# A pooling mixer run chunk by chunk, and transposing DMAs issued a tile ahead

## The chip, the cores and the metric

One Trainium2 chip, all 8 cores, one launch. Every core works on its own 33 chunks of 128 positions (half of one of four sequences, with two chunks of overlap); no core waits for another. The metric is device time in microseconds of the slowest core. Engines are named as in the profile: PE is TensorE (PEld its weight loads), DVE is VectorE, ACT is ScalarE, POOL is GpSimd, SP is SyncE. SP and POOL are used here to issue DMAs; what a queue issues, it issues in program order, and an instruction that waits holds those behind it.

## The reference

Four layers on x of shape (4, 8192, 1024). Layers 0 and 2 mix tokens with a gated MLP (A), layers 1 and 3 with pooling (B); each is followed by a SwiGLU (F) of hidden size 2816. Every sub-layer is x + RMSNorm(f(RMSNorm(x))).

```
def mixer_a(h, w_in, ln_g, ln_b, w_s, b_s, w_out):
    u, v = split(gelu(h @ w_in))                 # 2048 each
    v = layernorm(v)                             # then, in chunks of 128 positions and 8 groups:
    sv = einsum('gts,bnsgd->bntgd', tril(w_s), v) + b_s
    return (u * sv) @ w_out
def mixer_b(h, w_in, w_grp, scale, w_out):
    p = h @ w_in                                 # 1024
    pooled = trailing mean over 2, 4, 8, 16 positions, by group of 256 channels, minus p
    return ((pooled @ w_grp per group) * scale) @ w_out
def swiglu(h): return (silu(h @ w_gate) * (h @ w_up)) @ w_down
```

## The kernel before, in words

A core runs eight passes over its 33 chunks: A, F, B, F, A, F, B, F. A pass has nine tiles, six of four chunks and then three of three. All weights of a pass stay in SBUF, as bf16; they are float32 in HBM and are cast by the loads, which POOL issues (wload, 1024 KB each as they land): GU 0 to 10 and DN 0 to 5 for F, WV, WU, WO for A, WBO, PM, WBI for B. The regions of the passes overlap, so a load for the next pass waits until the last reader of its place is done: GU 2 to 5 lie over WV and WU, GU 0 and 1 over BIAS and WSM, GU 10 and DN 0 to 2 over WO, DN 3 and 4 over V; GU 6 lies over PM, GU 7 and 8 over WBI, GU 9 and 10 over W2. A load can also be tied to an earlier instruction (`after`).

The residual x lives in HBM as xs between passes. At the end of a chunk's work `post` takes its output from a pair of PSUM banks: ACT squares it with a sum (the square itself goes to the chunk's HB buffer, one of two, as junk), DVE forms the reciprocal root, writes TMP (L516), adds to XR (L518), and SP stores xs. One post later `finish` writes the normed input of the next pass to the same HB buffer (L424), SP stores it as hs and loads a further XR (L314). Each post ends with `hstep`, which issues one transposing DMA (L471) from hs into H, the transposed input of a tile; H has two buffers. `hload(t + 2)` queues a tile's transposes when a tile's H is read out, and `hall` at the start of a tile issues what is left of its own. After the last chunk of a pass, outputs are `deferred` into the next pass's first tile, and loads wait in `todo`, one popped after every second step (jn) of a SwiGLU tile.

In F a tile runs 22 steps (jn) of 16 matmuls against GU, then the DN products chunk by chunk. In A a tile runs v products by chunk, interleaved with the output products of the tile before, then 16 u products with the gating (sp). In the first tile of all, no post has been: the input norms (`pre0`) come from x_in by way of XR or XP. In B a tile runs the input products of all its chunks (p_work, 16 matmuls each), then four pooling groups (pool_work), and the output products of the tile before are placed between by a sum of weights. W2, the product of the group weights and the output weights, is formed on the chip after the first tile's input products (setup_w2). PSUM is taken in turn, eight banks, by ones (`single`) or by twos (`pair`).

All matmuls stand at L317 and all ACT instructions at L325, as they go through helpers, so tiles tell them apart: W,PL is B's output product, WBI,H its input product, PM,P the pooling, WBO,WGT the forming of W2.

Of the kernel before, what the change touches and what calls it, by code (L numbers as in the profile page):

```python
# [14 lines left out]
KC = 8  # L15
T = 512
# [178 lines left out]
def build_nc():  # L195
# [95 lines left out]
    WSA = [Buf("WSA%d" % i, b, 1024, F32) for i, b in enumerate((114688 + 3 * 4096, 10240))]  # L291
# [87 lines left out]

    cnt = {"xp": len(first.chunks), "xr": 0, "pre": 0, "post": 0}  # L380
# [38 lines left out]
    def square(src, keys, junk, s, col):  # L419
        act(junk.v(), src, AF.Square, keys, junk.k() + (("st", s),), scale=0.5, accum=ST[s].v(col, 1))  # L420
# [10 lines left out]
    def pre0():  # L431

        q = cnt["pre"]
        if q >= len(pre_list):
            return None
        cnt["pre"] = q + 1
        t, c = pre_list[q]
        ci = t.chunks.index(c)
        xb = XR[q] if t is first else XP[q % 2]
        hb = HB[hbuf()]  # L440
        s = stat()
        square(xb.v(), xb.k(), hb, s, 0)
        rstd(s, 1)
        normed(xb, GP0, hb, s, 0)
        o_, keys = hcols(t, ci)
        if t is first:
            b = single()
            pb = bank(b).bitcast(BF16)
            for k in range(KC):
                p_, i_ = pb[:, k * 128:(k + 1) * 128], hb.v(k * 128, 128)  # L450
                S.add("pe", lambda e, p_=p_, i_=i_: e.transpose(p_, i_, IDN.v()), hb.k(k * 128, 128) + IDN.k(), kb(b))
            return act(o_, pb.rearrange("p (k t) -> p k t", k=KC), AF.Copy, kb(b), keys)
        S.add("sp", lambda e: e.dma_start_transpose(out=o_, in_=hb.v()), hb.k(), keys,
              dsem=sem("tr%d_%d" % (t.idx % 2, ci)))
        xp_load()
# [3 lines left out]
    def hload(i):  # L459

        if i < len(tiles) and tiles[i].pidx > 0:
            for ci in range(len(tiles[i].chunks)):
                hq.append((tiles[i], ci))

    def hstep():
        if not hq:
            return
        t, ci = hq.pop(0)
        o_, keys = hcols(t, ci)
        in_ = hs[t.chunks[ci]]  # L470
        S.add("sp", lambda e: e.dma_start_transpose(out=o_, in_=in_), (("hs", t.chunks[ci]),), keys,  # L471
              dsem=sem("hl%d_%d" % (t.idx % 2, ci)))

    def hall(t):
        while hq and hq[0][0] is t:
            hstep()
# [103 lines left out]
    last = {"pe": None}  # L580
# [17 lines left out]
    def tile_f(t):  # L598
        l, n, h = t.layer, t.n, t.h
        np_ = next_pass(t) if t.last else None  # L600
        order = list(range(NJ))
        if t.i == 0 and passes[t.pidx - 1][0] == "B":
            order = [8, 9, 10, 11, 16, 17, 14, 15, 12, 13] + list(range(0, 8)) + list(range(18, NJ))
        elif t.i == 0:
            order = list(range(4, 8)) + list(range(0, 4)) + list(range(8, NJ))
# [88 lines left out]
    def tile_a(t, prev):  # L694
        j, n, h = t.layer // 2, t.n, t.h
# [4 lines left out]
        if t.i == 0:  # L700
            setup_ws(j)
# [74 lines left out]
        for fc in range(16):  # L776
# [58 lines left out]
    def out_b(t, ci):  # L835
        pl = PL[t.i % 2]
        return project(lambda k: pl.v(k * T + ci * 128, 128), lambda k: pl.k(k * T + ci * 128, 128), KC,
                       lambda k, hf: W2.v(k * D + hf * 512, 512), lambda k, hf: W2.k(k * D + hf * 512, 512))

    def tile_b(t, prev):  # L840
        j, h, pl = t.layer // 2, t.h, PL[t.i % 2]
        nch = len(t.chunks)
        np_ = next_pass(t)
        npl = len(prev.chunks) if prev is not None else 0
# [3 lines left out]
        wl = [lambda a, q=q: ld_gu(np_[1], q, a) for q in range(6)]  # L848
        wl += [lambda a, q=q: ld_dn(np_[1], q, a) for q in range(6)]

        def p_work(ci):
            c = t.chunks[ci]
# [6 lines left out]
            if ci == 0 and prev is None:  # L859
                flush()  # L860
            if ci < nch - 1:
                return
            hload(t.idx + 2)
            if t.i == 0:
# [3 lines left out]
            if t.last:
                for q in (8, 7):
                    ld_gu(np_[1], q)  # L870

        def pool_work(g):
            b = pair()
            for hf in range(2):
                fc = g * 2 + hf
                for li, c in enumerate(t.chunks):
                    pm = 1024 if c == 0 else 0
                    o_ = bank(b + hf)[:, li * 128:(li + 1) * 128]
                    pc, pp = P[c % NP], P[(c - 1) % NP]
                    mm(o_, pc.v(fc * 128, 128), PM.v(pm + g * 128, 128), True, c == 0,  # L880
                       pc.k(fc * 128, 128) + PM.k(), kb(b + hf))
                    if c > 0:
                        mm(o_, pp.v(fc * 128, 128), PM.v(512 + g * 128, 128), False, True,
                           pp.k(fc * 128, 128) + PM.k(), kb(b + hf))
            o3 = pl.v(g * 2 * T, 2 * T).rearrange("p (f t) -> p f t", f=2)[:, :, 0:nch * 128]
            i3 = bank(b, 1024).rearrange("p (f t) -> p f t", f=2)[:, :, 0:nch * 128]
            act(o3, i3, AF.Copy, kb(b, 2), pl.k(g * 2 * T, nch * 128) + pl.k(g * 2 * T + T, nch * 128))

        steps = [(2.0, p_work, ci) for ci in range(nch)] + [(nch / 4.0, pool_work, g) for g in range(4)]
        total = sum(w for w, _, _ in steps)  # L890
        at, done = 0.0, 0
        for w, fn, a in steps:
            fn(a)
            at += w
            while done < npl and at >= (done + 1) * total / npl - 0.6:
                post(out_b(prev, done))
                done += 1
        if not t.last:
            return
        ld_gu(np_[1], 6)  # L900

        def last_out(ci):
            post(out_b(t, ci))
            if ci == nch - 1:
                for q in range(9, 11):
                    ld_gu(np_[1], q)
        for ci in range(nch):
            deferred.append(lambda ci=ci: last_out(ci))
# [6 lines left out]
    dma("pool", "idn", IDN.v(), ident_d, (), IDN.k())  # L915
    ld_v(0, 0)
    dve(lambda e: e.memset(ONE.v(), 1.0), (), ONE.k())
    for ci in range(len(first.chunks)):
        op = pre0()
        if ci < 3:  # L920
            ld_v(0, 1 + ci, [op])
    ld_ws(0)
    dma("sp", "gv", GV.v(), gvec_d, (), GV.k())
    ld_bs(0)
    for _ in range(2):
        xp_load()
    load_gain(GPRE, "gpre", gain_row(1, False))
    load_gain(GPOST, "gpost", gain_row(0, True))
    for t in tiles:
# [5 lines left out]
        else:  # L935
            tile_b(t, prev)
# [95 lines left out]
```

How the kernel before makes its waits and increments, by code:

```python
        def run(eng_name, eng):  # L129
            seen = {}
            for op in ops[eng_name]:
                need = {}
                for d in op.deps:
                    if d.dsem is not None:
                        sem, val = d.dsem, d.dval
                    else:
                        sem, val = engsem[d.eng], d.sigidx
                    k = id(sem)
                    if k not in need or need[k][1] < val:
                        need[k] = (sem, val)
                for k, (sem, val) in need.items():
                    if seen.get(k, 0) < val:
                        eng.wait_ge(sem, val)
                        seen[k] = val
                inst = op.fn(eng)
                if op.dsem is not None:
                    inst.then_inc(op.dsem, 16)
                elif op.sig:
                    inst.then_inc(engsem[eng_name], 1)
# [18 lines left out]
            @block.sync  # L168
            def _(e):
                run("sp", e)
                for sem, cnt in self.dma_count.items():
                    e.wait_ge(sem, cnt)
```

## Time and profile before

| | |
|---|---|
| median of 3 runs | 6134.85 us (6126.59 to 6888.05) |
| profiled execution | 6151.16 us, span 6149.6 us (core 6; the cores lie between 6087.8 and 6149.6) |
| busy, share of the span | PE 94%, PEld 45%, DVE 39%, ACT 27%, POOL 1% |
| chain that ended last | PE 86%, DMA 6%, DVE 3%, SP queue 2%, issue 2%, ACT 1% |
| mean granted TensorE clock, core 6 | 0.976 |
| DMA share, whole span | SP's queue 26.5%, POOL's queue 10.2% |

The busy shares are averages over eight unlike passes. The passes follow each other at about 805, 1802, 2143, 3112, 3862, 4847 and 5186 us. A wait is put down to whatever came last by the profile; idle time of an engine other than the one that sets the end costs nothing.

### The profile page before, as it was taken

Reading aid. Unit: us, or ns where it says so; the run is one execution under the profiler, and the core shown is the slowest. Engines: PE = TensorE matmul, PEld = TensorE weight load, DVE = VectorE, ACT = ScalarE, POOL = GpSimd, SP = SyncE. Lnnn points to the kernel's source line nnn. Section 1 sums busy time; section 2 is a strip of 40 time slices with the busy share of each in tenths; the row PEclk is TensorE's granted clock in tenths of the full one; section 3 lists DMA queues with packets and bytes.
Section 4 is the critical chain, followed back from the end, with each engine's and each line's share of the span. In section 5 each row is a group of like instructions: output and inputs, shape, how many; then the busy total and the mean of one; then the engine's idle time right before and its main releaser. Section 6 shows DMA issues by size and latency. Waiting matters only on the chain.

```text
span 6149.6 us, 81340 instructions; the slowest of 8 cores (6087.8 to 6149.6 us)
## 1 busy us (share of the span) xinstructions
PE 5805.4 (94%) x29316; PEld 2796.3 (45%) x29316; DVE 2399.8 (39%) x5109; ACT 1636.1 (27%) x2950; POOL 54.9 (1%) x107
## 2 busy tenths in 40 slices
PE   6999979999998799999989998799999987999999
PEld 3444434444554344445534444344445543444455
DVE  4666622323334432332335655132232344222222
ACT  3444411211224321111234443121121343111111
POOL 0000000000000000000000000000000000000000
PEclk9999989999999899999999999899999998999999
DMA  8342392211248831211362224821121587212110
GB/s 154 98 110 81 82 138 64 77 42 52 61 112 201 199 98 42 63 59 45 88 115 73 78 79 87 119 86 47 47 76 47 135 214 175 60 49 55 33 59 28
DMA packets 406859, 542.38 MB, mean 88 GB/s; under 512 B 289472, under 2 KB 289728, under 8 KB 393920
## 3 DMA queue, kind: packets, MB, share of 16 engines
q1 hardware_dynamic: 391632, 433.58, 26.5%
q0 software_dynamic: 14832, 103.59, 10.2%
q8 instruction: 241, 3.95, 0.3%
q14 instruction: 154, 1.26, 0.1%
HBM read 373.53 MB, written 198.97 MB: 93 GB/s over the span
## 4 chain that ended last, share of the span: by engine, by line
PE 86%; DMA 6%; DVE 3%; SPq 2%; issue 2%; ACT 1%; DVEq 0%; ACTq 0%; POOLq 0%
PE ps L317 86%; DMA H<-hs 3%; DMA DN<-w_dn 1%; DMA hs<-HB 1%; SPq L471 1%; ACT HB L325 1%; SPq L314 1%; DVE TMP L516 1%; DVE HB L424 1%; DVE XR L518 0%; DMA XR<-x_in 0%; DVE ST L416 0%; DVEq L143 0%; DVE ST L415 0%; DVE ST L414 0%
## 5 line engine op out<-in xcount | busy, mean ns | idle before, releaser
L317 PE MATMUL ps<-H,GU 128*128 128x512 bf16 (+1 forms) x12672 | 2527.0, 362 | 88.9 <-DMA H<-hs 88.9
L317 PEld LDWEIGHTS ps<-H,GU 128*128 128x128 bf16 x12672 | 1241.9, 98 | 1367.5 <-issue 102.7
L317 PE MATMUL ps<-DN,G 128*128 128x512 bf16 x5808 | 1272.2, 381 | 41.3 <-DMA DN<-w_dn 41.3
L617 DVE TENSOR_TENSOR G<-ps,SG 128x512 bf16<-128x512 f32 (+1 forms) x792 | 511.7, 646 | 1678.9 <-PE ps L317 1601.0
L325 ACT ACTIVATE SG<-ps 128x512 f32<-128x512 f32 (+1 forms) x792 | 444.2, 561 | 1940.5 <-PE ps L317 1547.0
L317 PEld LDWEIGHTS ps<-DN,G 128*128 128x128 bf16 x5808 | 569.8, 98 | 736.8 <-issue 60.1
L325 ACT ACTIVATE HB<-ps 128x1024 bf16<-128x1024 f32 x264 | 270.4, 1024 | 1736.9 <-PE ps L317 1592.0
L406 DVE TENSOR_SCALAR ST<-ST 128x2 f32<-128x2 f32 (+1 forms) x340 | 54.9, 161 | 1534.6 <-ACT HB L325 1534.4
L317 PE MATMUL ps<-H,WU 128*128 128x512 bf16 (+1 forms) x2304 | 501.7, 366 | 23.1 <-ACT U L325 23.1
L317 PE MATMUL ps<-WV,H 128*128 128x512 bf16 x2112 | 469.5, 381 | 25.5 <-DVE BIAS L653 25.3
L317 PE MATMUL ps<-WO,U 128*128 128x512 bf16 x2112 | 466.3, 379 | 0.0
L516 DVE SCALAR_TENSOR_TENSOR TMP<-ps,ST,GPOST 128x1024 f32<-128x1024 f32 x264 | 338.8, 1283 | 31.2 <-DVE ST L416 3.1
L518 DVE TENSOR_TENSOR XR<-TMP,XR 128x1024 f32<-128x1024 f32 x264 | 323.3, 1225 | 46.2 <-DVE TMP L516 45.8
L317 PEld LDWEIGHTS ps<-WV,H 128*128 128x128 bf16 x2112 | 206.7, 98 | 273.8 <-issue 30.8
L317 PEld LDWEIGHTS ps<-WO,U 128*128 128x128 bf16 x2112 | 206.6, 98 | 249.2
L317 PEld LDWEIGHTS ps<-H,WU 128*128 128x128 bf16 x2304 | 218.7, 99 | 219.8 <-issue 32.7
L317 PE MATMUL ps<-W,PL 128*128 128x512 bf16 x1056 | 268.9, 413 | 45.5 <-DVE TMP L516 45.5
L424 DVE SCALAR_TENSOR_TENSOR HB<-XR,ST,GPRE 128x1024 bf16<-128x1024 f32 x231 | 295.4, 1279 | 5.2 <-DVE ST L416 0.9
L325 ACT ACTIVATE HB<-XR 128x1024 bf16<-128x1024 f32 x235 | 248.1, 1056 | 110.2 <-DMA hs<-HB 42.7
L317 PE MATMUL ps<-WBI,H 128*128 128x512 bf16 x1056 | 240.3, 383 | 22.5 <-DMA H<-hs 15.2
L325 ACT ACTIVATE U<-ps 128x512 bf16<-128x512 f32 (+1 forms) x288 | 155.1, 559 | 257.1 <-PE ps L317 257.1
L325 ACT ACTIVATE V<-ps 128x512 bf16<-128x512 f32 x264 | 156.6, 594 | 236.7 <-PE ps L317 236.5
(61 smaller groups left out, 1994.1 us busy)
## 6 DMA issues: line engine op xcount, KB each, us to landing
xs<-XR SPq DMA_DIRECT2D x231, 512.0 KB, 2.8
XR<-xs SPq DMA_DIRECT2D x231, 512.0 KB, 4.3
hs<-HB SPq DMA_DIRECT2D x231, 256.0 KB, 2.4
GU<-w_gu POOLq DMA_DIRECT2D x44, 1024.0 KB, 12.9
DN<-w_dn POOLq DMA_DIRECT2D x20, 1024.0 KB, 27.9
XR<-x_in SPq DMA_DIRECT2D x33, 512.0 KB, 5.0
y_out<-XR SPq DMA_DIRECT2D x33, 512.0 KB, 3.2
XP<-x_in SPq DMA_DIRECT2D x29, 512.0 KB, 4.9
```

The costliest lines, as they stand in the source:

```text
L314: S.add(q, lambda e: e.dma_start(out=out, in_=in_), reads, writes, dsem=sem(name), after=after)
L317: return S.add("pe", lambda e: e.matmul(out, lhsT=lhsT, rhs=rhs, start=start, stop=stop), reads, writes)
L325: return S.add("act", lambda e: e.activation(out=out, in_=in_, func=func, **kw), reads, writes)
L406: dve(lambda e: e.tensor_scalar(out=x, in0=b.v(0, w), scalar1=EPS * 256.0, scalar2=None, op0=ALU.add), ks, ks)
L424: dve(lambda e: e.scalar_tensor_tensor(out=hb.v(), in0=xb.v(), scalar=r, in1=gain.v(), op0=ALU.mult, op1=ALU.mult), xb.k() + gain.k() + (( ...
L471: S.add("sp", lambda e: e.dma_start_transpose(out=o_, in_=in_), (("hs", t.chunks[ci]),), keys, dsem=sem("hl%d_%d" % (t.idx % 2, ci)))
L516: dve(lambda e: e.scalar_tensor_tensor(out=TMP.v(), in0=pv, scalar=r, in1=GPOST.v(), op0=ALU.mult, op1=ALU.mult), kb(b, 2) + GPOST.k() + ( ...
L518: dve(lambda e: e.tensor_tensor(out=xb.v(), in0=TMP.v(), in1=xb.v(), op=ALU.add), TMP.k() + xb.k(), xb.k())
L617: dve(lambda e, o_=o_, a_=a_, s_=s_: e.tensor_tensor(out=o_, in0=a_, in1=s_, op=ALU.mult), kb(b + 1) + SG.k(0, n), G.k(j * T, n))
```

## The change

The pooling tile runs chunk by chunk: input product of a chunk, output product of the chunk before, pooling of the chunk; P and PL are rings of three chunk buffers. W2 is formed at the second chunk. One output product is deferred into the next pass, not three. The twelve weight loads that the pass issues for the next one (GU 0 to 5, DN 0 to 5) are tied to single chunks, and GU 6 to 10 are issued one by one in the first SwiGLU tile after the pass, which therefore runs its steps in natural order. `hload(i)` first issues what is left for tile i - 1, and `hstep` issues a second transpose if it is for the very next tile. After a gMLP pass DN 3 and 4 are loaded with GU 7 and 9, and DN 5 before DN 1 and 2. In the very first tile the norms and transposes of the four chunks alternate with the first column of v products, and the next tile's norms move into the u products. The diff, cut:

```diff
-    PL = [Buf("PL%d" % i, GREG + i * 8192, 4096, BF16) for i in range(2)]
-    NP = 5
-    P = [Buf("P%d" % i, GREG + 16384 + i * 2048, 1024, BF16) for i in range(NP)]
+    NP = 3
+    PL = [Buf("PL%d" % i, GREG + 12288 + i * 2048, 1024, BF16) for i in range(NP)]
+    P = [Buf("P%d" % i, GREG + 12288 + (NP + i) * 2048, 1024, BF16) for i in range(NP)]
...
-    WSA = [Buf("WSA%d" % i, b, 1024, F32) for i, b in enumerate((114688 + 3 * 4096, 10240))]
+    WSA = [Buf("WSA%d" % i, b, 1024, F32) for i, b in enumerate((GREG + 16384, 10240))]
...
     def hload(i):
+        if i - 1 < len(tiles):
+            hall(tiles[i - 1])
...
-    def hstep():
-        if not hq:
-            return
+    def hone():
         t, ci = hq.pop(0)
...
+    def hstep():
+        if hq:
+            hone()
+        if hq and hq[0][0].idx <= last["t"] + 1:
+            hone()
...
         order = list(range(NJ))
-        if t.i == 0 and passes[t.pidx - 1][0] == "B":
-            order = [8, 9, 10, 11, 16, 17, 14, 15, 12, 13] + list(range(0, 8)) + list(range(18, NJ))
-        elif t.i == 0:
+        if t.i == 0 and passes[t.pidx - 1][0] == "A":
             order = list(range(4, 8)) + list(range(0, 4)) + list(range(8, NJ))
...
         if t.idx == 0:
+            hb = [pre0()[1]]
             for vb in range(4):
                 for ci in range(nch):
+                    if vb == 0:
+                        hb.append(pre0()[1]) if ci + 1 < nch else None
+                        op = tr0(ci, hb[ci])
+                        if ci < 3:
+                            ld_v(0, 1 + ci, [op])
                     op = v_block(ci, vb)
...
+                if vb == 0:
+                    first_loads()
+                    setup_ws(j)
                 ld_u(0, vb, [op])
             setup_bias(j)
-            for _ in range(npre):
-                pre0()
             ln_v(0, nch)
...
-                    for q in range(3, 4):
-                        ld_u(j, q, [op])
+                    ld_u(j, 3, [op])
+                    hall(tiles[t.idx + 1])
...
+            if t.idx == 0 and fc in (2, 5, 8, 11):
+                pre0()
...
-        for q in range(6, 11):
-            todo.append(lambda a, q=q: ld_gu(np_[1], q, a))
-        for q in range(6):
+        todo.extend([lambda a: ld_gu(np_[1], 6, a), lambda a: (ld_gu(np_[1], 7, a), ld_dn(np_[1], 3, a)),
+                     lambda a: ld_gu(np_[1], 8, a), lambda a: (ld_gu(np_[1], 9, a), ld_dn(np_[1], 4, a))])
+        todo.append(lambda a: ld_gu(np_[1], 10, a))
+        for q in (0, 5, 1, 2):
             todo.append(lambda a, q=q: ld_dn(np_[1], q, a))
...
+        for ci, c in enumerate(t.chunks):
             b = pair()
             for k in range(KC):
                 for hf in range(2):
                     mm(bank(b + hf), h.v(k * T + ci * 128, 128), WBI.v(k * D + hf * 512, 512), k == 0, k == KC - 1,
                        h.k(k * T + ci * 128, 128) + WBI.k(k * D + hf * 512, 512), kb(b + hf))
             op = act(P[c % NP].v(), bank(b, 1024), AF.Copy, kb(b, 2), P[c % NP].k())
+            if ci == len(t.chunks) - 1:
+                hload(t.idx + 2)
+            if c == 0:
                 flush()
+            elif c == 1:
                 setup_w2()
+            if c > 0:
+                post(out_b(c - 1))
+            if wl and c % 5 in (2, 4):
+                wl.pop(0)([op])
             b = pair()
+            pm = 1024 if c == 0 else 0
+            pc, pp = P[c % NP], P[(c - 1) % NP]
+            for fc in range(8):
+                g = fc // 2
+                o_ = ps[:, b * 512 + fc * 128:b * 512 + (fc + 1) * 128]
+                mm(o_, pc.v(fc * 128, 128), PM.v(pm + g * 128, 128), True, c == 0,
+                   pc.k(fc * 128, 128) + PM.k(), kb(b + fc // 4))
+                if c > 0:
+                    mm(o_, pp.v(fc * 128, 128), PM.v(512 + g * 128, 128), False, True,
+                       pp.k(fc * 128, 128) + PM.k(), kb(b + fc // 4))
+            act(PL[c % NP].v(), bank(b, 1024), AF.Copy, kb(b, 2), PL[c % NP].k())
         if not t.last:
             return
...
+        deferred.append(lambda c=c: post(out_b(c)))
+        todo.append(lambda a: None)
+        for q in range(6, 11):
+            todo.append(lambda a, q=q: ld_gu(np_[1], q, a))
```

## Rows read from the trace of the kernel before

**Rows 1.** PE's waits, whole span: releaser, us in total, times, longest.
```profile
PE ps L317 <- DMA H<-hs: 104.1, 13, 36.2
PE ps L317 <- DVE TMP L516: 74.1, 20, 7.2
PE ps L317 <- DMA DN<-w_dn: 41.3, 11, 19.5
PE ps L451 <- DVE HB L424: 32.5, 4, 12.9
PE ps L317 <- DVE BIAS L653: 25.3, 1, 25.3
...
PE ps L317 <- ACT P L325: 14.3, 12, 2.5
...
PE ps L317 <- DVE V L686: 4.9, 4, 3.6
```

**Rows 2.** Timeline of PE: start us, us, work, [idle before <-releaser].
```profile
88.65 3.57 PE L317 MATMUL ps<-H,WU 128*128 128x512 bf16 x8 [9.22 <-ACT U L325]
...
805.02 9.46 PE L317 MATMUL ps<-H,GU 128*128 128x512 bf16 x32 [23.23 <-DMA H<-hs]
...
3862.38 9.94 PE L317 MATMUL ps<-H,GU 128*128 128x512 bf16 x32 [36.18 <-DMA H<-hs]
```

**Rows 3.** Timeline of PE, start of the first pooling pass.
```profile
1802.72 13.98 PE L317 MATMUL ps<-WBI,H 128*128 128x512 bf16 x64
1816.53 7.07 PE L317 MATMUL ps<-WBO,WGT 128*128 128x512 bf16 x32
1823.44 3.29 PE L317 MATMUL ps<-PM,P 128*128 128x128 bf16 x56
```

**Rows 4.** Timeline of SP's queue: start us, us to issue, transposing DMAs.
```profile
775.76 13.75 SPq L471 DMA_TRANSPOSE H<-hs  x1
...
1803.06 1.24 SPq L471 DMA_TRANSPOSE H<-hs  x1
...
1853.65 11.43 SPq L471 DMA_TRANSPOSE H<-hs  x1
...
3819.77 29.39 SPq L471 DMA_TRANSPOSE H<-hs  x1
```

**Rows 5.** Windows, both pooling passes: us, busy by engine, PEclk, DMA share, GB/s.
```profile
1802.00:2143.00 341.00, 276.59 (x1566) 136.14 (x1564) 162.33 (x358) 138.27 (x197) 7.93 (x15) 0.92 0.85 193
4847.00:5186.00 339.00, 274.19 (x1564) 135.51 (x1563) 162.66 (x357) 138.28 (x197) 7.93 (x15) 0.92 0.83 194
```

**Rows 6.** Chain, one post in the first pooling pass: start us, us, work.
```profile
1887.35 1.12 ACT HB L325 x2
...
1888.61 1.16 ACT HB L325 x2
...
1892.03 1.29 DVE TMP L516
...
1894.71 1.21 DVE HB L424
```

**Rows 7.** DMA queues, 1802 to 2143 us: packets, MB, share of 16 engines.
```profile
q1 hardware_dynamic: 48505, 50.25, 58.1%
q0 software_dynamic: 2160, 15.21, 26.2%
```

**Rows 8.** DMA queues in a quiet stretch, 2300 to 2900 us.
```profile
q1 hardware_dynamic: 27648, 30.94, 17.0%
```

**Rows 9.** Timeline of POOL's queue, loads of GU 0 and 1.
```profile
788.25 1.06 POOL L314 DMA_DIRECT2D GU<-w_gu  x2 [11.35 <-DVE MSA L767]
...
3832.70 1.06 POOL L314 DMA_DIRECT2D GU<-w_gu  x2 [11.39 <-DVE MSA L767]
```

**Rows 10.** DMA issues of the page, GU loads: KB, median us to landing.
```profile
GU<-w_gu POOLq DMA_DIRECT2D x44, 1024.0 KB, 12.9
```

**Rows 11.** DMA issues, 1852 to 1853 us: KB, us to landing.
```profile
hs<-HB SPq DMA_DIRECT2D x1, 256.0 KB, 16.5
```

More of the change, by code:

```diff
@@ L378, in load_gain @@
         dma("sp", name, buf.v(), gains[r].partition_broadcast(128), (), buf.k())
+    last = {"pe": None, "t": 0}
     cnt = {"xp": len(first.chunks), "xr": 0, "pre": 0, "post": 0}
@@ L419, in square @@
     def square(src, keys, junk, s, col):
-        act(junk.v(), src, AF.Square, keys, junk.k() + (("st", s),), scale=0.5, accum=ST[s].v(col, 1))
+        return act(junk.v(), src, AF.Square, keys, junk.k() + (("st", s),), scale=0.5, accum=ST[s].v(col, 1))
     def normed(xb, gain, hb, s, col):
@@ L433, in pre0 @@
         q = cnt["pre"]
-        if q >= len(pre_list):
-            return None
         cnt["pre"] = q + 1
         t, c = pre_list[q]
-        ci = t.chunks.index(c)
         xb = XR[q] if t is first else XP[q % 2]
@@ L441, in pre0, with tr0 @@
         s = stat()
-        square(xb.v(), xb.k(), hb, s, 0)
+        op = square(xb.v(), xb.k(), hb, s, 0)
         rstd(s, 1)
         normed(xb, GP0, hb, s, 0)
[L445 to L455, printed above, removed]
+        if t is not first:
+            o_, keys = hcols(t, t.chunks.index(c))
+            S.add("sp", lambda e: e.dma_start_transpose(out=o_, in_=hb.v()), hb.k(), keys,
+                  dsem=sem("tr%d_%d" % (t.idx % 2, t.chunks.index(c))))
+            xp_load()
+        return op, hb
+    def tr0(ci, hb):
+        o_, keys = hcols(first, ci)
+        b = single()
+        pb = bank(b).bitcast(BF16)
+        for k in range(KC):
+            p_, i_ = pb[:, k * 128:(k + 1) * 128], hb.v(k * 128, 128)
+            S.add("pe", lambda e, p_=p_, i_=i_: e.transpose(p_, i_, IDN.v()), hb.k(k * 128, 128) + IDN.k(), kb(b))
+        return act(o_, pb.rearrange("p (k t) -> p k t", k=KC), AF.Copy, kb(b), keys)
     hq = []
     def hload(i):
+        if i - 1 < len(tiles):
+            hall(tiles[i - 1])
         if i < len(tiles) and tiles[i].pidx > 0:
@@ L472, in hstep @@
               dsem=sem("hl%d_%d" % (t.idx % 2, ci)))
+    def hstep():
[3 more added lines that the diff above has]
+            hone()
     def hall(t):
         while hq and hq[0][0] is t:
-            hstep()
+            hone()
     pending = []
@@ L577, in next_pass @@
         return passes[t.pidx + 1] if t.pidx + 1 < npass else None
-    last = {"pe": None}
     def project(lhs, lkeys, nk, rhs, rkeys):
@@ L598, in tile_f @@
     def tile_f(t):
+        last["t"] = t.idx
         l, n, h = t.layer, t.n, t.h
@@ L694, in tile_a @@
     def tile_a(t, prev):
+        last["t"] = t.idx
         j, n, h = t.layer // 2, t.n, t.h
@@ L699, in tile_a @@
         hall(t)
-        if t.i == 0:
+        if t.i == 0 and t.idx:
             setup_ws(j)
@@ L833, in setup_w2, with out_b, tile_b @@
                 dve(lambda e, o_=o_, i_=i_: e.tensor_copy(out=o_, in_=i_), kb(b, 2), W2.k(d * D, D))
-    def out_b(t, ci):
-        pl = PL[t.i % 2]
-        return project(lambda k: pl.v(k * T + ci * 128, 128), lambda k: pl.k(k * T + ci * 128, 128), KC,
+    def out_b(c):
+        pl = PL[c % NP]
+        return project(lambda k: pl.v(k * 128, 128), lambda k: pl.k(k * 128, 128), KC,
                        lambda k, hf: W2.v(k * D + hf * 512, 512), lambda k, hf: W2.k(k * D + hf * 512, 512))
-    def tile_b(t, prev):
-        j, h, pl = t.layer // 2, t.h, PL[t.i % 2]
-        nch = len(t.chunks)
+    def tile_b(t):
+        last["t"] = t.idx
+        j, h = t.layer // 2, t.h
         np_ = next_pass(t)
-        npl = len(prev.chunks) if prev is not None else 0
         hall(t)
@@ L847, in tile_b @@
             setup_g(j)
[L848 to L852, printed above, removed]
+            wl.extend([lambda a, q=q: ld_gu(np_[1], q, a) for q in range(6)])
+            wl.extend([lambda a, q=q: ld_dn(np_[1], q, a) for q in range(6)])
+        for ci, c in enumerate(t.chunks):
             b = pair()
@@ L858, in p_work @@
             op = act(P[c % NP].v(), bank(b, 1024), AF.Copy, kb(b, 2), P[c % NP].k())
-            if ci == 0 and prev is None:
+            if ci == len(t.chunks) - 1:
+                hload(t.idx + 2)
+            if c == 0:
                 flush()
[L861 to L864, printed above, removed]
+            elif c == 1:
                 setup_w2()
-            for f in wl[2 * (t.i - 1):2 * t.i] if t.i else ():
-                f([op])
@@ L868, in p_work @@
[L868 to L872, printed above, removed]
-            b = pair()
[L874 to L897, printed above, removed]
+            if c > 0:
+                post(out_b(c - 1))
+            if wl and c % 5 in (2, 4):
+                wl.pop(0)([op])
@@ L898, in tile_b @@
+            act(PL[c % NP].v(), bank(b, 1024), AF.Copy, kb(b, 2), PL[c % NP].k())
         if not t.last:
             return
[L900 to L908, printed above, removed]
+        deferred.append(lambda c=c: post(out_b(c)))
+        todo.append(lambda a: None)
+        for q in range(6, 11):
+            todo.append(lambda a, q=q: ld_gu(np_[1], q, a))
@@ L911, in build_nc, with first_loads @@
+    wl = []
+    def first_loads():
+        ld_ws(0)
+        dma("sp", "gv", GV.v(), gvec_d, (), GV.k())
+        ld_bs(0)
+        for _ in range(2):
+            xp_load()
+        load_gain(GPRE, "gpre", gain_row(1, False))
+        load_gain(GPOST, "gpost", gain_row(0, True))
     xr_load()
@@ L915, in build_nc @@
     dma("pool", "idn", IDN.v(), ident_d, (), IDN.k())
+    dve(lambda e: e.memset(ONE.v(), 1.0), (), ONE.k())
     ld_v(0, 0)
[L917 to L928, printed above, removed]
     for t in tiles:
@@ L935, in build_nc @@
         else:
-            tile_b(t, prev)
+            tile_b(t)
     flush()
```

## The prediction

> **What bounds the kernel now.** TensorE does: the page counts PE busy for 94% of the span and 86% of the chain that ended last. The rest, some 340 us, is what can be won, so the next view is PE's waits [rows 1]. Read them by stage: first-tile waits (HB, one of the ACT U, V), waits for H and DN where a gMLP pass gives way to a SwiGLU pass, one wait for BIAS, and a family (TMP, P, some of H) that belongs to the pooling passes. The timeline shows the three large ones outside the pooling passes [rows 2]. There the first 32 matmuls after the gap take 9.5 to 9.9 us, where 64 at full speed take 14.0 [rows 3], so a gap costs some 2.5 us more than its length.
>
> Next comes SP, whose queue is in order. A transposing DMA takes 1.24 us to issue alone, but 11 to 29 us while weight loads of the POOL queue are in flight [rows 4]. The first and the last of those rows are the fourth chunk of a SwiGLU pass's first tile, issued when that tile begins: they are the H gaps of 23.2 and 36.2 us.
>
> **The change, part by part.** The sum is made against the profiled execution's own 6151.2 us (span 6149.6).
>
> *Pooling passes.* Each lasts about 340 us [rows 5]. What PE must do in one: 33 input products and 32 output products of 16 matmuls at 14.0/4 = 3.5 us, 33 x 16 - 8 = 520 pooling matmuls at 3.3/56, or 30.6 us, and 7.1 for the fused weights [rows 3]; 265 us. So 75 us a pass is waiting and slow clock (0.92 granted [rows 5]). The old order put posts wherever a weight sum allowed, and PE ran into PSUM pairs still held: 74.1 us for TMP, 14.3 for P [rows 1]. In the new order every chunk is p, output product of the chunk before, pooling: 3.5 + 3.5 + 0.9 = 7.9 us, three pairs. An output pair is asked for again by the pooling of the next chunk, 7.9 us after its product ended; it is free when TMP has been written, 1893.32 - 1887.35 = 6.0 us after [rows 6]. P is copied behind the output product, PL behind the next p. DVE's post chain ends 8.6 us after the product, of which the first 2.4 are ACT's, so DVE needs 6.2 of 7.9. The PSUM and copy waits should go; next late is the DMA.
>
> In the pooling pass the DMA engines are busy 0.85 of 341 us at 193 GB/s [rows 5], 198 us for SP's queue and 89 for POOL's [rows 7]. POOL's 15.21 MB are 14.5 loads, so 6.15 us each. Three loads (GU 6, 7, 8) move into the next pass, where DMA is little used, and one post's transfers come in: 287 - 18 + 5 = 274 us. At the price of a quiet stretch (17.0% of 600 us for 30.94 MB at 1.57 MB a chunk, thus 19.7 chunks and 5.2 us a chunk [rows 8]) it would be 33 x 5.2 + 11.5 x 6.15 = 242. So the new pass has PE and DMA near each other: 265 against 242 to 274. Lower end 265; upper end 274/0.85 = 322, if DMA can be kept no busier than before. I take 290, nearer the floor, because the loads come singly and a blocked transpose now holds SP for some 6 us of a 7.9 us period and not 11. Each pass gains 50, and as one output product is deferred into the next pass and not three, 7 us there: (50 + 7) + (49 + 7) = **-113** (-49 to -163).
>
> By the Trainium skill (HBM Reference, Specifications) a core has about 358 GB/s; at that rate 341 us x 193 GB/s = 65.8 MB would take an estimated 184 us, DMA would not bind, and the pooling term would be -163, which is the first rival below. No run yet shows 358 GB/s in this kernel; the busy share of 0.85 at 193 speaks against it.
>
> *gMLP to SwiGLU, H.* Two transposes a post, so the first SwiGLU tile's four are issued by the second post of the last gMLP tile, ahead of the cluster of GU loads. SP's later work there (xs, hs, XR) slides back by one issue of 1.24 us [rows 4], covered by the rest of the tile. With H there, GU is late next: the tile starts with GU 2 and 3, and wants GU 0 two groups (14.0 us) later, at 805.0 - 23.2 + 14.0 = 795.8 and 3862.4 - 36.2 + 14.0 = 3840.2. GU 0 is issued at 788.3 and 3832.7, when the last gating reads are done [rows 9], and a load lands 12.9 us after issue [rows 10]: 801.2 and 3845.6, so 5.4 us of wait each. 23.2 + 36.2 - 11 + 2 x 2.5 = **-53** (-20 if GU 0 takes as long as the longest blockage, 29 us [rows 4]; -64 if it costs nothing).
>
> *DN.* The waits add up to 41.3 us [rows 1]. The last DN load is issued at the end of step 17 and not 21, some 14 us sooner, and DN 3 and 4, whose room is free early, go in between. But total bytes are the same and PE arrives 23 to 36 us earlier. Half of it: **-21** (0 to -41).
>
> *Start.* The second tile's norms leave the ACT queue ahead of the U products and are spread over them: the 9.2 us gap [rows 2] and the 4.9 for V [rows 1] go. The third XP load stands on SP behind the first one's norm and transpose; if it lands late, ACT holds the U products back again, with the eight PSUM banks as slack, and up to the 9.2 us returns. Alternating norms and v blocks can move three blocks (3 x 1.75 us) into the waits for HB (32.5 in all [rows 1]); but the copy of chunk 0 now stands behind the square of chunk 1 on ACT, and the next norms behind the gelus, so I take 1 us (-5 to +3). The first loads on SP keep their order, as nothing of SP lies between; on POOL, WV 1 to 3 wait for copies that come some 5 us later, hidden behind the first column of blocks. Sum **-15** (-5 to -18).
>
> *At nothing:* the BIAS wait (25.3 us [rows 1]): BSB's load still stands on SP behind three posts' transposes and the WU loads. GU 6 to 10 after a pooling pass: issued eight steps ahead of use (28 us); the cover is a DMA queue with nothing else of POOL's in it; if a load took over 28 us, each could cost the excess. The earlier fused weights are the same 32 matmuls.
>
> Sum: -113 - 53 - 21 - 15 = -202, so 5949 for the profiled execution. That one lies 16 us above the median of 6134.85; half of this I put to its own DN waits, which go anyway: **5940**.
>
> **The rivals.** *Pooling passes at PE's floor.* DMA overlaps perfectly: 50 us less, 5890. For: PE's and DMA's needs are both under 275. Against: 0.85 busy already.
>
> *DMA paces the pooling passes.* They take 322: 64 us more, 6004. For: the two queues' 287 us [rows 7]. Against: loads no longer paired.
>
> *The entry to SwiGLU gives back what it saves.* H lands early, but GU 0 or DN, whose bytes are the same and whose need is earlier, are waited for instead, or the transposes are held up by GU 2's load anyway: 74 us more, 6014. For: the 29 us blockage [rows 4] shows how slow the queues are there. Against: the pieces are asked for earlier.
>
> *Slower: the hs store paces ACT.* Two HB buffers alternate; a post's square overwrites the buffer whose store was issued two posts earlier. That store is issued 8.6 us after its product ended, the square comes 15.8 after it: 7.2 us to land. One store with two loads in flight took 16.5 [rows 11], 9.3 too late. If each of 12 loads a pass catches two stores, a pass is 265 + 12 x 18.6 = 488: +396, 6336. It is slower once a pass exceeds 449. With one store caught at each load it would be 377, 6114 in all. Against: single loads.
>
> **How the numbers follow.** Forecast 0.48; floor 0.15; DMA pace 0.14; give-back 0.13; both of these (6078) 0.07; hs 0.03. A change of 2% (123 us) is about what this measurement tells from none: faster lies below 6012, slower above 6258. The forecast, the floor, over half of the DMA pace and under half of the give-back are faster: 0.77; hs slower: 0.03; 0.20 between. The range 5875 to 6050 leaves out the lowest of the floor case, both losses together and hs.
>
> **What would show it.** In the changed profile: TMP and P nearly gone from PE's waits; pooling passes of 290 us, DMA share 0.95 in them; transposes of the first SwiGLU tile issued 1 to 2 us each, before the GU cluster; a wait of some 5 us for GU there; DN halved; BIAS still 25; no PE gap near 88 us. I am wrong if hs stores land over 7 us through most of a pooling pass, or if DN waits grow by what H loses.

## The result, and the profile after

The changed kernel is faster: the ratio of its time to that of the kernel before is 0.9767, 95 % interval [0.9738, 0.9796], some 143 us less. The plain medians of four executions each, 6545 us after and 6343 before, say nothing of this, as in most of them the cores of one die run at a lower granted clock: such executions are left out of every ratio here, and where the profiled one is of that kind (the changed kernel, e4, e5) only cores 4 to 7, the other die, are read. The ratio compares 5983, 5985 and 5995 us against 6127 and 6135. The forecast was 5940 (0.968), its range of 5875 to 6050 holds all three.

Core 6 is read here, which is the core of the rows of before: span 5987.4 us against 6149.6, thus 162 less. First its windows, roughly by pass (us; busy by engine; PEclk, DMA share, GB/s): gMLP, SwiGLU, pooling, SwiGLU, and further down the second pooling pass. The fourth window ends some 42 us inside the gMLP pass that follows.

```profile
0.00:770.00 770.00, 704.25 (x3667) 344.44 (x3732) 471.77 (x1127) 336.11 (x665) 9.45 (x21) 0.98 0.43 110
770.00:1754.00 984.00, 962.36 (x4638) 461.93 (x4713) 312.75 (x622) 188.06 (x337) 9.53 (x18) 0.99 0.36 76
1754.00:2051.00 297.00, 267.98 (x1566) 134.79 (x1596) 172.08 (x380) 141.64 (x202) 6.36 (x12) 0.97 0.90 219
2051.00:3060.00 1009.00, 972.40 (x4677) 466.20 (x4751) 313.99 (x634) 203.19 (x371) 6.89 (x13) 0.98 0.34 73
...
4700.00:5012.00 312.00, 266.10 (x1564) 134.28 (x1592) 173.00 (x379) 141.56 (x202) 6.36 (x12) 0.96 0.91 208
```

The pooling passes [rows 5] are 44 and 27 us shorter, at a clock of 0.97 and 0.96 and a DMA share of 0.90 and 0.91. TensorE's waits over the whole span of core 6 (total, times, longest) stand against [rows 1]:

```profile
PE ps L317 <- ACT PL L325: 48.8, 19, 17.8
PE ps L317 <- DMA GU<-w_gu: 34.3, 5, 15.8
PE ps L317 <- ACT U L325: 20.3, 3, 13.7
...
PE ps L317 <- DVE BIAS L659: 16.9, 1, 16.9
PE ps L317 <- DMA H<-hs: 14.8, 2, 8.2
PE ps L456 <- DVE HB L425: 11.0, 2, 10.7
PE ps L317 <- DMA DN<-w_dn: 9.6, 2, 6.7
...
PE ps L317 <- DVE TMP L524: 3.7, 2, 1.8
PE ps L317 <- ACT P L325: 2.7, 2, 1.4
```

H is down from 104.1 to 14.8, TMP from 74.1 to 3.7, P from 14.3 to 2.7, DN from 41.3 to 9.6, HB from 32.5 to 11.0. Two large waits are new: 48.8 us for PL, which ACT writes in the pooling passes (16.6 and 32.2 in the two), and 34.3 us for GU (8.1 in the first SwiGLU pass, 10.4 in the second, 15.8 in the last). The timeline of TensorE shows where they and the entries lie (start, us, work, [idle before <-releaser]; a piece is cut where its view ends):

```profile
95.67 1.87 PE L317 MATMUL ps<-H,WU 128*128 128x512 bf16 x4 [13.67 <-ACT U L325]
...
770.12 2.10 PE L317 MATMUL ps<-H,GU 128*128 128x512 bf16 x9 [0.52 <-issue]
...
776.81 7.07 PE L317 MATMUL ps<-WO,U 128*128 128x512 bf16 x31
...
797.53 7.07 PE L317 MATMUL ps<-H,GU 128*128 128x512 bf16 x31
...
2050.80 1.44 PE L317 MATMUL ps<-H,GU 128*128 128x512 bf16 x3 [6.59 <-DMA H<-hs]
...
2129.54 2.72 PE L317 MATMUL ps<-H,GU 128*128 128x512 bf16 x6 [9.45 <-DMA GU<-w_gu]
...
3738.96 2.32 PE L317 MATMUL ps<-H,GU 128*128 128x512 bf16 x10 [0.57 <-issue]
...
4860.79 1.44 PE L317 MATMUL ps<-W,PL 128*128 128x512 bf16 x3 [17.83 <-ACT PL L325]
...
5088.35 1.87 PE L317 MATMUL ps<-H,GU 128*128 128x512 bf16 x4 [15.85 <-DMA GU<-w_gu]
```

The gaps of 23.2 and 36.2 us where gMLP gives way to SwiGLU [rows 2] are 0.5 and 0.6 (770.12 and 3738.96). The first tile's transposes are issued among the last posts, as forecast: SP's timeline has two in 2.86 us at 723.04 and two in 3.98 us at 741.32, ahead of the loads of GU 0 and 1 at 776.07.

Since a core's spread is as large as some of the terms, the passes are compared below as medians over cores. A pass runs from the first matmul on its own weights to that of the next, so the wait at an entry belongs to the pass that ends there. Columns: A gMLP, F SwiGLU, B pooling, in order of time. The rows e1 to e7 are the experiments below. Cores 4 to 7 for the changed kernel, e4 and e5, all eight for the others.

| us | A0 | F0 | B1 | F1 | A2 | F2 | B3 | F3 |
|---|---|---|---|---|---|---|---|---|
| before | 820 | 981 | 334 | 954 | 757 | 982 | 334 | 964 |
| changed | 775 | 973 | 299 | 965 | 714 | 962 | 314 | 967 |
| e1: four hs buffers | 780 | 962 | 286 | 951 | 722 | 962 | 294 | 958 |
| e2: gains in rows | 788 | 962 | 299 | 962 | 717 | 991 | 296 | 967 |
| e3: transposes later | 781 | 966 | 300 | 947 | 717 | 966 | 301 | 963 |
| e4: old transposes | 811 | 964 | 306 | 1012 | 762 | 965 | 299 | 986 |
| e5: old DN order | 779 | 963 | 293 | 949 | 715 | 981 | 299 | 970 |
| e6: four input buffers | 776 | 962 | 299 | 959 | 716 | 969 | 298 | 972 |
| e7: all three | 776 | 965 | 290 | 946 | 725 | 974 | 288 | 957 |

F0 and F2, the SwiGLU passes behind gMLP, have a floor: 961.3 to 961.5 us where TensorE waits for nothing in them or at their entry, at a granted clock of 1.00. In the changed kernel six of those eight passes on cores 4 to 7 are at it, in the kernel before none of sixteen.

### The profile page after: what moved, and what is told of

Its sections match the earlier page's. It is cut to its first block, busy times and chain, and to the rows that moved or that the text cites. A ratio compares the mean times of both kernels' runs of the same rounds, so it can differ in the third digit from the quotient of the medians.

```text
span 6321.9 us, 80877 instructions; the slowest of 8 cores (5955.0 to 6321.9 us)
## 1 busy us (share of the span) xinstructions
PE 6028.6 (95%) x28831; PEld 2863.3 (45%) x29316; DVE 2402.8 (38%) x5117; ACT 1634.6 (26%) x2944; POOL 55.2 (1%) x107
## 4 chain that ended last, share of the span: by engine, by line
PE 88%; DMA 5%; issue 3%; DVE 3%; ACT 1%; another core or an unknown queue 1%; SPq 0%; DVEq 0%; ACTq 0%; POOLq 0%
PE ps L317 88%; DMA hs<-HB 2%; DMA DN<-w_dn 1%; ACT HB L325 1%; DMA GU<-w_gu 1%; DVE TMP L524 0%; DVE HB L425 0%; DMA XP<-x_in 0%; DMA WV<-w_av 0%; DVE XR L526 0%; DMA XR<-x_in 0%; DMA BSB<-a_b_s 0%; DVE MSA L781 0%; DVE ST L417 0%
## 5 line engine op out<-in xcount | busy, mean ns | idle before, releaser
L317 PE MATMUL ps<-H,GU 128*128 128x512 bf16 (+1 forms) x12502 | 2675.3, 378 | 112.2 <-DMA GU<-w_gu 59.4
L317 PEld LDWEIGHTS ps<-H,GU 128*128 128x128 bf16 x12672 | 1282.8, 101 | 1498.0 <-issue 451.1
L317 PE MATMUL ps<-DN,G 128*128 128x512 bf16 x5686 | 1335.8, 397 | 38.4 <-DMA DN<-w_dn 29.1
L317 PEld LDWEIGHTS ps<-DN,G 128*128 128x128 bf16 x5808 | 587.8, 101 | 781.0 <-issue 301.5
L325 ACT ACTIVATE HB<-XR 128x1024 bf16<-128x1024 f32 x235 | 248.1, 1056 | 116.3 <-DVE XR L526 41.3
L317 PE MATMUL ps<-WBI,H 128*128 128x512 bf16 x1024 | 260.4, 408 | 2.3
```

The source lines that it names most:

```text
L317: return S.add("pe", lambda e: e.matmul(out, lhsT=lhsT, rhs=rhs, start=start, stop=stop), reads, writes)
L325: return S.add("act", lambda e: e.activation(out=out, in_=in_, func=func, **kw), reads, writes)
```

## The experiments

All are edits of the changed kernel, compared with the kernel before. Theory: the changed kernel falls short of the forecast through the two new waits, PL (the stores of hs hold ACT back) and GU (transposes ahead run among weight loads). No run measures e1's buffers together with e3's hold, the old start alone, or the new pooling pass without the other parts.

**e1, four buffers for hs** in pooling tiles 0 to 7, where the room of XP is free.

```diff
+    HB += [Buf("HBX%d" % i, GREG + i * 2048, 1024, BF16) for i in range(2)]
     def hbuf():
-        rot["hb"] = (rot["hb"] + 1) % NHB
+        tl = tiles[last["t"]]
+        rot["hb"] = (rot["hb"] + 1) % (4 if tl.kind == "B" and tl.i < 8 else NHB)
```

> The changed kernel with four HB buffers instead of two while the first eight tiles of a pooling pass run (two more in the part of the G region that the pooling tile leaves free). Theory: what is left in the pooling passes above PE's 265 us is ACT waiting for the hs store of two posts before to leave its HB buffer (106 us of such waits on core 6 in both passes, and behind them PE's 49 us for PL). Then ACT's wait for hs and PE's wait for PL nearly vanish, the passes go from 297 and 312 to 270 to 280 us each, and the kernel gains some 50 us: ratio to before about 0.968. Rival: the DMA engines, 0.90 busy, set the pace. Then the wait moves to H, XR or TMP, the passes stay at 290 to 312, and the ratio stays at 0.977.

Measured: ratio 0.981 [0.9736, 0.9885], whose interval lies above the 0.968 that was expected and holds the 0.9767 of the changed kernel; the passes tell more. First the changed kernel on core 4, first pooling pass: a wait of ACT (before squares into HB) and the window.

```profile
ACT HB L325 <- DMA hs<-HB: 57.8, 11, 7.3
...
1734.00:2036.10 302.10, 267.75 (x1594) 134.32 (x1593) 172.28 (x379) 141.37 (x202) 6.34 (x12) 0.98 0.88 215
```

Then the same pass and core of e1, first and last line of ACT's waits, and the windows of both pooling passes:

```profile
ACT HB L326 <- PE ps L318: 49.0, 18, 6.8
...
ACT HBX L326 <- DVE XR L528: 3.0, 1, 3.0
...
1737.30:2013.80 276.50, 262.91 (x1593) 134.07 (x1591) 173.00 (x379) 142.60 (x202) 6.36 (x12) 0.98 0.97 235
4679.50:4960.40 280.90, 265.90 (x1594) 134.79 (x1593) 172.29 (x379) 142.49 (x202) 6.36 (x12) 0.98 0.97 230
```

In that pass ACT no longer waits for a store of hs, and on this core the passes are 276 and 281 us. It is the best core: the medians over all cores are 286 and 294. The 299 and 314 of the changed kernel come from four cores, and in e2, e3 and e6, whose pooling code is that of the changed kernel, the medians are 296 to 301; with e7, which has the four buffers too (290 and 288), the buffers are worth 2 to 14 us a pass. The 270 to 280 that were expected came in three of e1's sixteen passes. Over the cores of e1 ACT's waits for stores fall to 0 to 30 us a pass, from 40 to 76, and TensorE's for PL to 0 to 17, from 15 to 37. In their place TensorE waits inside the pass for H, whose transposes come late: up to 21 us in e1 and 31 in e7, and nothing of this kind in the changed kernel. So the stores did hold the pooling passes up, and the rival, the DMA engines, stands right behind them: they are 0.97 to 1.03 busy in these passes at 213 to 236 GB/s. The about 358 GB/s that the Trainium skill gives a core (HBM Reference, Specifications) are not reached here with the DMA engines full, and the measured rate decides.

**e2, gains stored one row per partition,** so that GPOST and GPRE are read plainly and not from one row for all partitions. It asks whether that read, next to the GU loads, causes the GU wait.

```diff
-    gains = dram("gains", [16, D])
+    gains = dram("gains", [16, 128, D])
-        dma("sp", name, buf.v(), gains[r].partition_broadcast(128), (), buf.k())
+        dma("sp", name, buf.v(), gains[r], (), buf.k())
```

> The changed kernel with the RMSNorm gains laid out in HBM as one row for each partition, so that their loads no longer read one row 128 times; the same 512 KB land. Theory: the broadcast read is what turns the DMA queues slow when it falls among weight loads (after the change GPOST is issued between the loads of GU 6 and 7, and they land 32 us late). Then the GU waits after the pooling passes (10 and 16 us on core 6) vanish, a gain load lands in under 10 us, a transpose behind it is blocked under 10 us and not 28 to 44, and the kernel gains 25 to 35 us: ratio about 0.972. Rival: transposes among weight loads make them slow, whoever reads what. Then GU waits of 10 to 16 us stay, and the ratio stays at 0.977.

Measured: ratio 0.9837 [0.9771, 0.9904]. Core 5, waits of TensorE and a transpose pair in SP's timeline:

```profile
PE ps L317 <- DMA GU<-w_gu: 48.6, 4, 27.9
```

```profile
2075.50 1.05 SPq L314 DMA_DIRECT2D GPOST<-gains  x1
2076.60 47.02 SPq L473 DMA_TRANSPOSE H<-hs  x2
```

GU is waited for as before, 27.9 us once (in F3; the pair shown, in F1, stands 47 us in the queue). Over the cores F1 has a wait for GU on seven and F3 on five. The kind of read is not the cause.

**e3, no transposes ahead while a first SwiGLU tile runs its 22 gate-up steps.**

```diff
     def hstep():
+        if last.get("hold"):
+            return
...
         hall(t)
+        last["hold"] = t.i == 0
         for jn, j in enumerate(order):
...
+        last["hold"] = False
         hload(t.idx + 2)
```

> The changed kernel without any transposing DMA while the 22 steps of a pass's first SwiGLU tile run; they are issued when its steps are done, a third of a tile before they are needed. If transposes among the weight loads make the queues slow, the GU waits after the pooling passes (10 and 16 us on core 6) vanish and the loads land in 8 to 13 us; ratio about 0.972. If the broadcast of GPOST does it, those waits stay as they are, and the ratio too (0.977), or gets worse by up to 10 us where the transposes come too late.

Measured: ratio 0.9728 [0.9682, 0.9775]. F1 is 945.6 to 947.1 us on seven of eight cores and has no wait for GU on any; F3 has none on cores 4 to 7, but 7.7 to 20.9 us on cores 0 to 3. (In e1, e2 and e6, without the hold, F1 has such a wait of 5 us or more on four, seven and five of eight cores.) And the edit does not do what its words say: SP reached the held transposes early all the same, since nothing ahead of them in its queue had to wait. They were issued 6.2 us after the first of the five GU loads and not 3.9 (core 4), behind one more hs store and the XR and GPRE loads, and three together. Core 4, changed kernel: the transposes at the end of the first pooling pass, the window in which they stand in SP's queue, and the GU loads of that stretch (count, KB, median us to landing).

```profile
2059.82 47.01 SPq L473 DMA_TRANSPOSE H<-hs  x2
...
2059.80:2106.80 47.00, 38.90 (x172) 17.00 (x170) 9.77 (x14) 7.16 (x12) 2.11 (x4) 0.94 1.14 105
...
GU<-w_gu POOLq DMA_DIRECT2D x5, 1024.0 KB, 41.3
```

And e3, same core and the same views:

```profile
2075.96 36.40 SPq L473 DMA_TRANSPOSE H<-hs  x3
...
2076.00:2112.40 36.40, 36.40 (x170) 16.45 (x169) 8.21 (x12) 6.58 (x11) 2.12 (x4) 1.00 1.03 215
...
GU<-w_gu POOLq DMA_DIRECT2D x5, 1024.0 KB, 12.8
```

In both, transposes stand in SP's queue for 36 to 47 us while five GU loads run. In e3 the DMA engines move 215 GB/s meanwhile and a load lands in 12.8 us; in the changed kernel they are as busy (shares of 1.03 and 1.14, thus full) and move 105, and a load takes 41.3. So the GU wait in F1 goes with where the transposes meet the loads. By the Trainium skill (Advanced Engine Details and Errata, X-Bar Transpose) transposing DMAs on this chip are as fast as ordinary ones; no run here times the two kinds apart, and the 105 GB/s with all engines busy shows that a mix of them need not be fast. Which part of the new place helps, the 2.3 us, the transfers that stand ahead or the three together, stays open, and F3 on cores 0 to 3 shows that it does not always help. Nor does the meeting alone cost time: in F0 of the changed kernel core 4 has two transposes in SP's queue for 43 us among the loads of GU and DN,

```profile
823.40:866.90 43.50, 43.50 (x203) 19.76 (x202) 9.69 (x14) 8.32 (x14) 2.64 (x5) 1.00 1.02 188
```

and DN lands in 19.1 us, in time, while core 6 has 131 GB/s in the same place, DN lands in 37.8 us and TensorE waits. What makes the one core slow and not the other is open. Behind gMLP, where six of the eight passes of the changed kernel lose nothing, e3 costs 5 us (966 against the floor), 2 to 5 us of them waits for DN.

**e4, transposes as in the kernel before:** one a post, the fourth chunk at the tile's start.

```diff
     def hload(i):
-        if i - 1 < len(tiles):
-            hall(tiles[i - 1])
...
     def hstep():
         if hq:
             hone()
-        if hq and hq[0][0].idx <= last["t"] + 1:
-            hone()
...
-                    hall(tiles[t.idx + 1])
```

> The changed kernel with the transposes issued as before: one a post, the rest at the start of their own tile. By the prediction's own step the two H gaps at the entry from a gMLP to a SwiGLU pass (23 and 36 us before, 0.5 after) come back, 50 to 65 us with the slow clock behind them: ratio 0.985 to 0.988. If the transposes issued ahead also shorten the pooling passes, these get longer than 297 and 312 by 10 us or more each and the ratio goes to 0.990. If the pooling passes are better with fewer transposes in a burst, they get shorter and the ratio stays below 0.984.

Measured: ratio 0.9949 [0.9927, 0.9971], a larger loss than any that was expected. Taken out of the changed kernel, the transposes ahead are worth 0.018, about 110 us, over three quarters of the whole gain. Core 4, entries to F0 and F1 in TensorE's timeline:

```profile
809.11 2.29 PE L317 MATMUL ps<-H,GU 128*128 128x512 bf16 x5 [33.86 <-DMA H<-hs]
...
2076.97 8.92 PE L317 MATMUL ps<-H,GU 128*128 128x512 bf16 x32 [13.79 <-DMA H<-hs]
...
2152.35 15.69 PE L317 MATMUL ps<-H,GU 128*128 128x512 bf16 x64 [7.75 <-DMA GU<-w_gu]
```

A0 and A2 are 36 and 47 us longer. The pooling passes keep their gain (306, 299), but F1 and F3 are 59 and 22 us longer than in the kernel before. On core 4 F1 waits for H not only at its entry but again at five of its later tiles, 3.0 to 5.3 us each:

```profile
2211.28 79.09 PE L317 MATMUL ps<-H,GU 128*128 128x512 bf16 x352 [5.25 <-DMA H<-hs]
```

With the 7.75 for GU these are 31 us; the rest of its 64 goes with a granted clock of 0.95 over the pass, which was 1.00 before. That H is late because one product is deferred into the pass and not three is an argument: no run changes that alone. The four passes B1 to F1 and B3 to F3 add up to 17 us more than before: with the old transposes, chunk by chunk gives back more than it saves. F0 and F2, at 964 and 965 against 981 and 982, show the DN order free of the transposes: waits for DN of at most 3 us on a core where the kernel before has 3 to 28.

**e5, down weights in the old order.**

```diff
-        todo.extend([lambda a: ld_gu(np_[1], 6, a), lambda a: (ld_gu(np_[1], 7, a), ld_dn(np_[1], 3, a)),
-                     lambda a: ld_gu(np_[1], 8, a), lambda a: (ld_gu(np_[1], 9, a), ld_dn(np_[1], 4, a))])
-        todo.append(lambda a: ld_gu(np_[1], 10, a))
-        for q in (0, 5, 1, 2):
+        for q in range(6, 11):
+            todo.append(lambda a, q=q: ld_gu(np_[1], q, a))
+        for q in range(6):
             todo.append(lambda a, q=q: ld_dn(np_[1], q, a))
```

> Only the order of the down weights that are loaded after a gMLP pass is put back (gate-up pieces 6 to 10, then down pieces 0 to 5 in order; everything else as changed). Theory: the new order is worth what its term says, about 10 us at each of the two SwiGLU passes behind gMLP, because pieces 3 and 4 land before the first down product asks for them. Then those two passes grow from 973 and 961 us to about 983 and 972, waits for DN come back (9.6 us in the changed kernel, to about 25 to 40), and the ratio to the kernel before goes from 0.977 to about 0.980. Rival: the bytes and their deadline are the same and the waits come from loads slowed by the transposes beside them, so the order moves nothing: both passes within 5 us of 973 and 961, DN waits at 5 to 15, ratio 0.977.

Measured: ratio 0.9785 [0.9728, 0.9842], inconclusive. Of the eight F0 and F2 passes on cores 4 to 7 four are within 0.2 us of the floor, one is at 963.8, and three are at 1001 to 1015 with 34 to 45 us of waits for DN and GU together. The new order does the same in e6 and e7 (up to 1010), while in e1, with the new order too, fifteen of sixteen are within 2 us of the floor. With transposes ahead, whether a core waits there is not decided by the order alone.

**e6, four input buffers at the start,** the two more lying where WO's last quarter is loaded later.

```diff
+    XP += [Buf("XP%d" % (2 + i), 106496 + i * 4096, 1024, F32) for i in range(2)]
+    def xpb(q):
+        return q - 4 if q < 8 else q % 2
...
-        for _ in range(2):
+        for _ in range(4):
             xp_load()
```

> Four buffers instead of two for the input blocks of the second gMLP tile, so that no input load has to be issued in the middle of the weight loads of the start. Theory: the 13.7 us wait of TensorE for U at 82 to 96 us, which goes back to one input load of 18.4 us from issue to landing beside the WO loads, goes away: first gMLP pass 775 to about 762 to 766 us, everything else unchanged, ratio 0.975. Rival: the wait is the WU or WO weights or the transposes H<-HB (one is 9.8 us in its queue there), and the wait returns under another name: pass within 4 us of 775.

Measured: ratio 0.9815 [0.976, 0.9871]; A0 is 776 where the changed kernel has 775, so the rival holds. In the changed kernel the third norm of the second tile waits on ACT for its input (core 6):

```profile
93.79 1.06 ACT L325 ACTIVATE HB<-XP 128x1024 bf16<-128x1024 f32 x1 [17.62 <-DMA XP<-x_in]
```

In e6, core 6, the input is there, and the same norm waits for its HB buffer, which a transpose still reads; that transpose stands 15.27 us in SP's queue.

```profile
76.50 15.27 SPq L450 DMA_TRANSPOSE H<-HB  x1
...
93.88 1.06 ACT L330 ACTIVATE HB<-XP 128x1024 bf16<-128x1024 f32 x1 [16.48 <-DMA H<-HB]
...
95.76 3.57 PE L322 MATMUL ps<-H,WU 128*128 128x512 bf16 x8 [12.54 <-ACT U L330]
```

**e7, all three:** e1, e6, and e3's hold behind pooling passes alone.

```diff
+        last["hold"] = t.i == 0 and passes[t.pidx - 1][0] == "B"
```

> Four store buffers in the first eight pooling tiles, no transposes ahead in the first SwiGLU tile after a pooling pass only, and four input buffers at the start. If the three causes found so far are separate and additive: first gMLP pass 764 us, pooling passes 284 and 293, SwiGLU passes after pooling 947 and 957, others as in the changed kernel (714, 961, 961): about 5885 us, ratio 0.959 to 0.965. If faster pooling passes only bring the weight loads of the next pass closer to their use, the SwiGLU passes behind them take 10 to 15 us back: about 5910, ratio 0.965 to 0.970.

Measured: ratio 0.9756 [0.9719, 0.9792]; 0.959 to 0.970 was expected. The pooling passes (290 and 288) and F1 and F3 (946, 957) come out near the theory, the latter with a wait for GU on one core alone, 2.4 us. But A0 stays at 776 (764 was expected), and F0 and F2 lie between 961 and 1010, by core. On core 7, F0, waits of TensorE between 770 and 1000 us and transposes in SP's timeline:

```profile
PE ps L323 <- DMA GU<-w_gu: 30.3, 2, 27.0
PE ps L323 <- DMA DN<-w_dn: 6.0, 2, 3.4
```

```profile
795.69 48.47 SPq L481 DMA_TRANSPOSE H<-hs  x2
...
855.49 60.25 SPq L481 DMA_TRANSPOSE H<-hs  x2
```

Transposes and weight loads meet here at the other entry, where these edits leave them alone: DN lands in 60.8 us and the DMA engines, all busy, move 123 GB/s in the second of these stretches. The mean over cores of the executions compared fell to 5944 us (5960 in the changed kernel), but the time is that of the slowest core, and on some core one of these passes is long. The ratio's interval overlaps that of the changed kernel: no version was shown to beat it.

## Why the prediction was right and where it was wrong

Forecast -202 us for the profiled execution, measured -162 between the two profiled executions of core 6. By passes (A0 805.0 to 770.1, F0 997.7 to 984.5, B1 340.0 to 296.1, F1 953.7 to 967.0, A2 765.9 to 721.2, F2 985.0 to 961.3, B3 338.5 to 311.9, F3 963.8 to 975.2):

| step | forecast | measured |
|---|---|---|
| pooling passes B1, B3 | -99 | -70.5 |
| F1, F3, fewer deferred products | -14 | +24.7 |
| entries: A2, F0, F2 and A0's 23.2 us for H (H, DN, clock, BIAS) | -74 | -105 |
| start: rest of A0 | -15 | -11.7 |

The range held, but the sum came near by luck in part: pooling and F1, F3 together fell 67 us short, and the entries gave 31 more than forecast. The steps that failed are "At nothing: GU 6 to 10" and, in the pooling term, the store of hs, which was left out of the sum.

- **Pooling.** Right in kind: TMP and P nearly gone, a DMA share of 0.9, 7.8 us a chunk where nothing waits (output products at 1880.8 and 1888.6). Mis-sized: 296 and 312 us, not 290. The step that failed is the post's square finding its hs buffer free, which the forecast priced at nothing outside a rival of chance 0.03. It is that rival's mechanism at a fraction of its price. The bound of 7.2 us for a store to land is kept by more than half of the stores (median 5.1 and 5.4 us in the two passes), so the sign named for being wrong did not show, but not by all: ACT waits 42.0 and 64.3 us for stores in the two passes of core 6, and TensorE's waits for PL, which stand behind them, are 16.6 and 32.2. The longest, in the chain around 4857 us of the changed kernel (start, us, work):

```profile
4832.37 24.87 DMA hs<-HB
...
4857.32 1.12 ACT HB L325 x2
...
4859.74 0.92 ACT PL L325
```

  It is the 17.83 us for PL above. e1 and e7 show that with two more buffers the passes come to 286 to 294 over the cores: the forecast's 290, but then with the DMA engines and H as the next limit.
- **"At nothing: GU 6 to 10".** This is the step that failed most. Its stated cover was a DMA queue without other POOL traffic and 28 us from issue to use. The transposes ahead, which the same change moves, came into that stretch: on core 6 the five loads of F1 land in a median of 27.9 us, on core 4 in 41.3. GU 9, issued at 2091.90, is asked for 28 us later and is there 9.45 us after that, the excess over 28 that the prediction named and priced at nothing. F1 and F3 grew by 13 and 11 us instead of losing 7 each: waits for GU of 10.4 and 15.8, one of 5.2 in F1 that no releaser explains, and the slower clock behind them. (The waits of 6.6 and 8.2 us for H at their entries belong to the pooling passes, where the kernel before has 17.0 and 12.4.) Without the GU wait the 7 us are there: 946.7 against 953.7 on core 6 in e3 for F1.
- **H behind gMLP.** The two gaps went whole. The 5.4 us for GU 0 never came. The prediction had it wanted two groups, 14.0 us, after the tile's start; but between the groups stand the gMLP's deferred output products (ps<-WO,U in the timeline above), so GU 0 is wanted 27.4 us after the start, at 797.53, and 21.5 us after its issue at 776.07. It landed in 9.8 us. The same products stand between the groups in the kernel before (814.32 and 828.13), so the sum could have had them. The profiled core also had the smallest first gap, 23.2 us against 39.7 to 48.7 on the other seven, so the median core gained more, 44 and 43 us in A0 and A2.
- **DN.** Forecast -21. F0 and F2 together became 36.9 us shorter on core 6, DN's own waits in the whole kernel 31.7. e4 shows the order at work when the transposes are old; e5 does not separate it from the transposes when they are ahead. How the 36.9 is shared stays open.
- **Start.** HB's waits fell from 32.5 to 11.0, but waits for WV (8.0), H from ACT (5.5) and MSA (4.9) took their place, and the third input load came late, as the bound allowed. In the first 110 us TensorE waits 43.8 us against 46.6. Over cores 4 to 7, A0 without its H wait is 770 to 789 against 776 to 782: from -12 (core 6) to +12 (core 5), median -1. That core 6 came near the -15 is luck; a gain of the start is not shown.
- **BIAS** stayed, at 16.9 instead of 25.3.

So of the rivals, two happened in small: the hs stores pace ACT now and then, and an entry to SwiGLU gives back part. On most cores that is the entry behind pooling, which the prediction had not meant; behind gMLP it is two of eight passes: F0 on core 6, with 8.1 us for GU and 9.6 for DN, and on core 7.

## What to carry to other kernels

A wait that is removed by issuing transfers earlier puts them beside others that were alone; cost the transfers of the new neighbourhood by the slowest row that shows such a pair, not by the median. Parts of a change can hold each other up: chunk by chunk was repaid in the next pass as long as the transposes were the old ones (e4), and with the transposes ahead it was a gain. Where the time is that of the slowest of eight cores, a wait that hits one core in four can decide the time, and passes compared core by core say more than the ratio. A median from four cores of one execution is a weak base: B3 is 314 us there and 296 to 301 in three other runs of the same pooling code.

## What the runs showed of the hardware

- Two transposing DMAs among five 1 MB casting loads: 105 GB/s with every DMA engine busy over 47 us, loads landing in 41.3 us; three behind other loads in the same queue: 215 GB/s, 12.8 us (e3). Two among loads of GU and DN behind gMLP: 188 GB/s on core 4 of the changed kernel, 131 on core 6, 123 on core 7 of e7, all with every DMA engine busy.
- With four buffers a pooling pass of e1 keeps the DMA engines busy to 0.97 to 1.03 at 213 to 236 GB/s, in this mix of transposes, 256 and 512 KB transfers and 1 MB loads.
- A SwiGLU pass behind gMLP without a wait in it or at its entry takes the same 961.3 to 961.5 us on every core that has one, in the changed kernel, e1, e2, e5, e6 and e7. In e5 three with 34 to 45 us of waits for weights were 39 to 54 us longer, at a granted clock of 0.97 to 0.98.
- Short waits cost more than their length: 31 us of them made F1 in e4 64 us longer on core 4, at a granted clock of 0.95 against 1.00 before.
